# Weights cast from f32 in two passes instead of one, five ring slots, and decay rows split ahead of the in-projection

## The chip, the cores and the metric

The kernel runs on the 8 NeuronCores of one Trainium2 chip. Each core works on one batch element and has its own copy of every input; the cores exchange nothing. The metric is device time in microseconds of the slowest core, lower is better. The engines are PE (TensorE, matrix products), DVE (VectorE), ACT (ScalarE), POOL (GpSimd) and SP (SyncE, which here only issues transfers). Transfers run on 16 DMA engines a core; a transfer issued by POOL goes through the software queue (q0), one issued by SP through the hardware queue (q1). Only POOL's transfers convert a type on the way, here f32 in HBM to bf16 in SBUF; these are called casts below.

## What is computed

A trunk of two layers over x of shape (8, 2048, 1024). Layer 1 is a Mamba-2 mixer (SSD) and a gated FFN with a short convolution; layer 2 is sliding-window attention with 16 query and 4 key heads and another such FFN. Cut to what matters:

```python
def reference(x, positions, ...):
    h = rms_norm(x, a_norm)
    z, xBC, dt = split(h @ in_proj)                  # 1024 -> 2048 + 4096 + 32
    xs, B, C = split(silu(causal_dwconv(xBC)))
    dt = softplus(dt + dt_bias); A = -exp(A_log)     # decay of 32 heads
    y = ssd_chunked(xs, dt, A, B, C) + xs * D
    x = x + group_rms_norm(y * silu(z)) @ out_proj   # 2048 -> 1024
    x = x + conv_ffn(x, layer 1)                     # 1024 -> 2 x 2816 -> 1024
    k, v = split(rms_norm(x) @ w_kv)                 # rotary on k
    x = x + sliding_window_sink_attention(q(x), k, v) @ w_o
    return x + conv_ffn(x, layer 2)
```

Every weight is f32 in HBM; the products are made in bf16.

## The kernel before

The 2048 tokens are four blocks of 512. For each block the kernel runs the mixer, its out-projection, FFN 1 (called l = 0), attention and FFN 2 (l = 1); it weaves stages of neighbouring blocks together. After block 0's mixer alone (`mixer_steps(0)`, `mixer_out(0)`) the order is: FFN 1 of block 0 with mixer 1; attention 0 with out-projection 1; FFN 2 of block 0, then FFN 1 of block 1, both beside mixer 2; attention 1 with out-projection 2; FFN 2 of block 1, then FFN 1 of block 2, beside mixer 3; and so on. `weave` merges lists of steps by their costs, and `Builder.schedule` then sets each engine's fixed order from modelled costs, by program order among what is ready. On the chip every engine and every issuing queue runs in that order and waits for semaphores.

Weights come in tiles of 128 x 2048 elements (0.524 MB in bf16): 33 for the mixer (one small tile for dt, three for each of 8 groups, 8 for the out-projection) and 76 for the rest (33 for each FFN, 10 for attention). Two rings in SBUF hold them, `mring` for the mixer and `fring` for the rest, each of 4 slots. `Ring.upto` issues the fill of a slot when the tile four places before it is freed. In block 0's pass (`first`) a fill is a cast from `w32`, issued by POOL; when the tile is first used, `Ring.get` issues a write-back of the slot to `w16` from SP, and the slot can be filled again only when the products and the write-back are done with it. In all later passes a fill is a load from `w16`, issued by SP. `Ring.gate` holds single fills back: entries 1 to 3 of `mring` until block 0's x is in, entries 0 to 3 of `fring` until groups 4 to 7 of mixer 0 are projected.

The mixer's decay is made in `dt1` (a running sum `e` by head, in tile Eb) and `dt3`: `split3` cuts `e` and `a3` into three bf16 parts each, in AHl and AHs, by eight DVE operations; both are written to HBM (`al_scr`, `as_scr`) and read back as rows of SR and SL (`rows(g)`), whose product `seg` gives the decay matrix of a group. Without the rows of group 0 its `seg` can't run, and PE's order can't go on. `dt3` stands here, beside the six product steps of group 0's in-projection:

```python
if g == 0:
    side = [(300.0, dt2), (300.0, dt3)]
...
    S += weave(inproj(g), [(800.0, lambda: None)] + side)
```

The weave puts it behind the fifth of the six. POOL also runs the state decay of the scan (`stmp = prevF * cdec`), four times a group.

Of the kernel before, what the change touches and what calls it, by code (L numbers as in the profile page):

```python
# [9 lines left out]
F32 = mybir.dt.float32  # L10
BF16 = mybir.dt.bfloat16
I32 = mybir.dt.int32
AF = mybir.ActivationFunctionType
# [5 lines left out]
TB = 512  # L19
# [592 lines left out]
class Ring:  # L612
# [17 lines left out]

    def add(self, key, tile, first):
        self.pos[key] = len(self.plan)
        self.plan.append((key, tile, first))

    def upto(self, i):
        while self.issued <= min(i, len(self.plan) - 1):
            j = self.issued
            _, tile, first = self.plan[j]
            slot = j % self.nslot
            if first:  # L640
                n = 768 if tile == 0 else SLOT
                o = self.K.dma("pool", self.buf[:, slot, 0:n], self.w32[tile][:, 0:n], f"{self.name}c{slot}")
                if j in self.gate:
                    o.deps.append(self.gate[j])
                    self.gate[j].signal = True
            else:
                n = 768 if tile == 0 else SLOT
                o = self.K.dma("sp", self.buf[:, slot, 0:n], self.w16[tile][:, 0:n], f"{self.name}{slot}")
                o.deps.append(self.written[tile])
            self.issued += 1  # L650

    def get(self, key):
        self.upto(self.low + self.nslot - 1)
        j = self.pos[key]
        _, tile, first = self.plan[j]
        slot = j % self.nslot
        assert j < self.issued and j >= self.low
        if first and tile not in self.written:
            n = 768 if tile == 0 else SLOT
            self.written[tile] = self.K.dma("sp", self.w16[tile][:, 0:n], self.buf[:, slot, 0:n], f"{self.name}w{slot}")  # L660
            self.written[tile].signal = True
        return self.buf[:, slot, :]
# [40 lines left out]
def build(dumps=()):  # L703
# [38 lines left out]
    written = {}  # L742
    mring = Ring(K, "mw", 4, w32_d, w16_d, written)
    fring = Ring(K, "fw", 4, w32_d, w16_d, written)
    ybuf = K.sb("ybuf", [128, 16, TB], BF16)
# [8 lines left out]
    Er = K.sb("Er", [128, 4, TB], BF16)  # L754
    Eb = K.sb("Eb", [128, 2, 512], BF16)
    Wt = K.sb("Wt", [128, 4, 512], BF16)
# [4 lines left out]
    stmp = K.sb("stmp", [128, 256], F32)  # L761
    AHl = K.sb("AHl", [96, TB], BF16)
    AHs = K.sb("AHs", [96, TB], BF16)
    eAb = K.sb("eAb", [96, TB], BF16)
    Ssb = K.sb("Ssb", [96, TB], F32)
    tokS = K.sb("tokS", [128, 4, 64], F32)
# [44 lines left out]
    for b in range(NBLK):  # L811
        for key in M_TILES:
            mring.add((b,) + key, TILE[key], b == 0)
    for key in A_TILES:
        mring.add((NBLK - 1,) + key, TILE[key], False)

    def f_plan(b, keys):
        for key in keys:
            fring.add((b,) + key, TILE[key], b == 0)
    for b in range(NBLK - 1):  # L820
# [82 lines left out]

    scratch = {}

    def flat(x, n):
# [14 lines left out]
    def mixer_steps(b):  # L921
# [17 lines left out]
        def dt1():  # L939
# [12 lines left out]
            def fbuf(x):  # L952
                v = x[:].rearrange("p a n -> p (a n)").bitcast(F32)[0:96, :]
                return [v[:, k:k + TB] for k in range(0, v.shape[1], TB)]
            e, d3, a3, r1, r2 = fbuf(Eb)[:1] + fbuf(Wt) + fbuf(Cs)
            sb = b % 2
# [3 lines left out]
            for t in range(4):  # L960
                sl = slice(t * 128, (t + 1) * 128)
                K.add("dve", (lambda en, sl=sl: en.tensor_tensor_scan(e[:, sl], onesf[0:96, :], a3[:, sl], 0.0, OP.mult, OP.add)),
                      [onesf[0:96, :], a3[:, sl]], [e[:, sl]], cost=400.0)
            K.act(eAb[:], e, AF.Exp)
            scratch[b, "er"] = K.dma("sp", er_d[sb], eAb[:], f"erw{sb}")
            if b >= 2:
# [7 lines left out]
            for t in range(4):  # L974
                sl = slice(t * 128, (t + 1) * 128)
                K.act(Ssb[:, sl], e[:, sl], AF.Exp, bias=e[:, t * 128 + 127:t * 128 + 128], scale=-1.0)
            K.tt(Ssb[:], Ssb[:], d3, OP.mult)

            def toks():
                bk = b_x() if solo else b_in()  # L980
                for t in range(4):
                    for k, src in ((0, Ssb[:]), (1, e)):
                        K.mm(ps[:, bk, t * 64 + 32 * k:t * 64 + 32 * k + 32], src[:, t * 128:(t + 1) * 128], selh)
# [4 lines left out]
        def dt3():  # L988
            e, a3, r1, r2 = scratch[b, "late"]
            sb = b % 2  # L990
            split3(AHl, e, r1)
            scratch[b, "al"] = K.dma("sp", al_d[sb], AHl[:], f"alw{sb}")
            split3(AHs, a3, r2)
            scratch[b, "as"] = K.dma("sp", as_d[sb], AHs[:], f"asw{sb}")
            for nm in ("al", "as"):
# [40 lines left out]
        def inproj(g):  # L1036
            out = []
            for i in range(6):
                def f(i=i):
# [5 lines left out]
                    if i % 2:  # L1045
                        mring.free(key)
                    if b == 0 and i == 5 and 4 <= g < 8:
                        last = K.all_ops[-1]
                        last.signal = True
                        fring.gate[g - 4] = last  # L1050
                        xload(1, g - 4).deps.append(last)
                    if i >= 4:
# [144 lines left out]
        for g in range(9):  # L1197
            side = ssd(g - 1) if g >= 1 else []
            if g == 0:
                side = [(300.0, dt2), (300.0, dt3)]  # L1200
            if g >= 2:
# [3 lines left out]
            if g < 8:  # L1205
                S += weave(inproj(g), [(800.0, lambda: None)] + side)
            else:
                S += side
# [440 lines left out]

    K.emit([f"out{tl}" for tl in range(4)] + [f"{r}w{i}" for r in ("mw", "fw") for i in range(4)])  # L1650
    return K, {}
# [74 lines left out]
```

How the kernel before makes its waits and increments, by code:

```python
        def run(eng, e):  # L522
            waited = {}
            nw = 0
            for op in self.ops[eng]:
                need = {}
                for d in op.deps:
                    dc = d.count
                    if need.get(d.semkey, 0) < dc:
                        need[d.semkey] = dc
                for k, v in need.items():
                    if waited.get(k, 0) < v:
                        e.wait_ge(sems[k], v)
                        waited[k] = v
                        nw += 1
                ins = op.fn(e)
                if op.signal:
                    ins.then_inc(sems[op.semkey], op.inc)
            if eng == "sp":
                for k in final_waits:
                    if k in cnt:
                        e.wait_ge(sems[k], cnt[k])
            stats[eng] = (len(self.ops[eng]), nw)
```

## Time and profile before

| | us |
|---|---|
| median of 3 runs | 2047.75 |
| lowest, highest | 2037.93, 2244.34 |
| profiled execution | 2035.03 |
| its span on the slowest core | 2034.0 |
| spans of the 8 cores | 2000.2 to 2034.0 |

The span runs from the first to the last instruction of a core. The profile's rows are of that slowest core, with times from the span's start. A DMA share is the mean busy share of the core's 16 DMA engines; PEclk is the granted clock of TensorE, with 1 for 2.4 GHz.

### The profile page before, as it was taken

Reading aid. Unit: us, or ns where it says so; the run is one execution under the profiler, and the core shown is the slowest. Engines: PE = TensorE matmul, PEld = TensorE weight load, DVE = VectorE, ACT = ScalarE, POOL = GpSimd, SP = SyncE. Lnnn points to the kernel's source line nnn. Section 1 sums busy time; section 2 is a strip of 40 time slices with the busy share of each in tenths; the row PEclk is TensorE's granted clock in tenths of the full one; section 3 lists DMA queues with packets and bytes.
Section 4 is the critical chain, followed back from the end, with each engine's and each line's share of the span. In section 5 each row is a group of like instructions: output and inputs, shape, how many; then the busy total and the mean of one; then the engine's idle time right before and its main releaser. Section 6 shows DMA issues by size and latency. Waiting matters only on the chain.

```text
span 2034.0 us, 34214 instructions; the slowest of 8 cores (2000.2 to 2034.0 us)
## 1 busy us (share of the span) xinstructions
PE 1850.5 (91%) x10024; PEld 823.4 (40%) x10024; DVE 1393.1 (68%) x2384; ACT 1191.9 (59%) x2140; POOL 204.5 (10%) x325
## 2 busy tenths in 40 slices
PE   5787798989888899999999999999999998989999
PEld 3333343434433343444443444444443344433344
DVE  6787477977666675587785776688776656774362
ACT  4688556756767464556577665576476643665330
POOL 1122001122120011000101000000102000020000
PEclk9889899999899999999999999999999999999999
DMA  9879778978556999945432544644423343443344
GB/s 221 195 175 214 188 150 199 211 186 218 144 156 154 221 210 216 280 151 151 156 116 76 162 162 158 203 154 139 148 84 104 128 154 118 145 125 104 118 152 156
DMA packets 111062, 330.59 MB, mean 163 GB/s; under 512 B 14752, under 2 KB 33312, under 8 KB 110880
## 3 DMA queue, kind: packets, MB, share of 16 engines
q1 hardware_dynamic: 95184, 271.56, 40.7%
q0 software_dynamic: 15696, 56.83, 18.1%
q8 instruction: 86, 1.41, 0.3%
q14 instruction: 96, 0.79, 0.1%
HBM read 318.78 MB, written 66.39 MB: 189 GB/s over the span
## 4 chain that ended last, share of the span: by engine, by line
PE 74%; DMA 11%; ACT 5%; issue 5%; DVE 4%; SPq 1%; POOL 0%; DVEq 0%; ACTq 0%; POOLq 0%
PE ps_ps L353 67%; PE ps_ps L366 6%; DMA sb_ring_fw<-w 5%; PE ps_ps L373 2%; DMA sb_ring_mw<-w 2%; DMA w<-sb_ring_fw 1%; DMA al_scr<-sb_AHl 1%; ACT sb_facc L391 1%; DMA sb_SL<-as_scr 1%; DMA sb_facc<-pos 1%; DVE sb_macc L417 1%; SPq L429 1%; DVE sb_uF L406 1%; ACT sb_macc L391 1%; DVE sb_hF L406 0%
## 5 line engine op out<-in xcount | busy, mean ns | idle before, releaser
L353 PE MATMUL ps_ps<-sb_hF,sb_ring_fw 128*128 128x512 bf16 x2464 | 578.8, 382 | 16.0 <-DMA sb_ring_fw<-w 9.7
L353 PE MATMUL ps_ps<-sb_hM,sb_ring_mw 128*128 128x512 bf16 (+1 forms) x1568 | 395.0, 389 | 24.6 <-DVE sb_macc L417 9.1
L353 PE MATMUL ps_ps<-sb_ring_fw,sb_uF 128*128 128x512 bf16 (+1 forms) x1696 | 394.8, 376 | 11.2 <-DVE sb_uF L406 4.6
L353 PEld LDWEIGHTS ps_ps<-sb_hF,sb_ring_fw 128*128 128x128 bf16 x2464 | 235.7, 98 | 298.6 <-issue 37.7
L417 DVE SCALAR_TENSOR_TENSOR sb_facc<-ps_ps,sb_cst,sb_facc 128x511 f32<-128x511 f32 (+2 forms) x400 | 295.9, 745 | 18.3 <-PE ps_ps L353 1.4
L391 ACT ACTIVATE sb_facc<-ps_ps,sb_cst 128x512 f32<-128x512 f32 x213 | 162.7, 766 | 167.8 <-PE ps_ps L353 156.1
L417 DVE SCALAR_TENSOR_TENSOR sb_macc<-ps_ps,sb_cst,sb_macc 128x511 f32<-128x511 f32 (+1 forms) x336 | 247.6, 743 | 12.7 <-PE ps_ps L353 1.4
L353 PEld LDWEIGHTS ps_ps<-sb_ring_fw,sb_uF 128*128 128x128 bf16 x1696 | 158.1, 98 | 202.9 <-issue 42.0
L353 PEld LDWEIGHTS ps_ps<-sb_hM,sb_ring_mw 128*128 128x128 bf16 (+1 forms) x1568 | 149.6, 100 | 205.0 <-issue 56.3
L406 DVE TENSOR_TENSOR sb_xR<-sb_xR,ps_ps 128x512 f32<-128x512 f32 x128 | 86.6, 684 | 122.9 <-PE ps_ps L353 121.4
L353 PE MATMUL ps_ps<-sb_ring_mw,sb_ybuf 128*128 128x512 bf16 (+1 forms) x608 | 156.1, 388 | 15.5 <-DMA sb_ring_mw<-w 10.3
L406 DVE TENSOR_TENSOR sb_uF<-sb_uF,ps_ps 128x512 bf16<-128x512 bf16 x176 | 117.9, 681 | 69.4 <-PE ps_ps L353 38.1
L391 ACT ACTIVATE sb_macc<-ps_ps,sb_cst 128x512 f32<-128x512 f32 x119 | 91.6, 771 | 103.0 <-PE ps_ps L353 92.0
L406 POOL TENSOR_TENSOR sb_stmp<-sb_prevF,sb_cdec 128x256 f32<-128x256 f32 x112 | 75.6, 675 | 577.1 <-DVE sb_prevF L406 437.0
L391 ACT ACTIVATE sb_prevB<-sb_prevF 128x256 bf16<-128x256 f32 x128 | 52.7, 412 | 118.9 <-PE ps_ps L366 50.0
L398 ACT ACTIVATE sb_uF<-sb_facc 128x512 bf16<-128x512 f32 x176 | 96.7, 619 | 25.7 <-DVE sb_facc L417 23.4
L353 PEld LDWEIGHTS ps_ps<-sb_ring_mw,sb_ybuf 128*128 128x128 bf16 x608 | 57.0, 100 | 92.0 <-issue 42.7
L391 ACT ACT_TABLE_LOAD x51 | 65.4, 1283 | 36.1 <-PE ps_ps L366 24.6
L406 DVE TENSOR_TENSOR sb_prevF<-sb_stmp,ps_ps 128x256 f32<-128x256 f32 x112 | 46.5, 415 | 58.0 <-PE ps_ps L353 51.6
L429 POOL DMA_DIRECT2D sb_ring_fw<-w x76 | 42.2, 555 | 399.6 <-PE ps_ps L353 350.6
L398 ACT ACT_TABLE_LOAD x49 | 62.9, 1283 | 32.0 <-DVE sb_facc L417 17.9
L353 PE MATMUL ps_ps<-sb_hM,sb_ring_fw 128*128 128x512 bf16 x352 | 78.0, 385 | 1.6 <-DVE sb_hM L406 1.6
(219 smaller groups left out, 2309.0 us busy)
## 6 DMA issues: line engine op xcount, KB each, us to landing
sb_ring_fw<-w SPq DMA_DIRECT2D x218, 512.0 KB, 3.8
sb_ring_mw<-w SPq DMA_DIRECT2D x106, 512.0 KB, 5.0
sb_ring_fw<-w POOLq DMA_DIRECT2D x76, 512.0 KB, 9.8
w<-sb_ring_fw SPq DMA_DIRECT2D x76, 512.0 KB, 8.7
sb_ring_mw<-w POOLq DMA_DIRECT2D x32, 512.0 KB, 9.5
w<-sb_ring_mw SPq DMA_DIRECT2D x32, 512.0 KB, 8.0
sb_Er<-er_scr SPq DMA_DIRECT2D x28, 512.0 KB, 8.2
sb_xR<-x SPq DMA_DIRECT2D x16, 512.0 KB, 7.8
```

Of the source, the lines that this page charges most:

```text
L353: return self.add("pe", lambda e: e.matmul(out, lhsT, rhs, start=start, stop=stop), [lhsT, rhs] + ([] if start else [out]), [out], cost=ma ...
L366: ins = e.matmul(out, lhsT, rhs, start=start, stop=stop)
L373: return self.add("pe", lambda e: e.transpose(out, in_, ident), [in_, ident], [out], cost=250.0 if _f32(in_) else 80.0)
L391: return self.add("act", lambda e: e.activation(out, in_, func, **kw), rd, wr, cost=c, tab=TABLE.get(func, 0))
L398: ins = e.activation(out, in_, func)
L406: return self.add(eng, lambda e: e.tensor_tensor(out, in0, in1, op), [in0, in1], [out], cost=c)
L417: return self.add("dve", lambda e: e.scalar_tensor_tensor(out, in0, scalar, in1, op0, op1), rd, [out], cost=190.0 + 1.1 * _n(out))
L429: return self.add(queue, lambda e: e.dma_start(out=out, in_=in_), [in_], [out], dma_sem=sem, cost=900.0 if queue == "pool" else 60.0, lat= ...
```

## The change

The flag `first` of a ring entry becomes the number of its pass. A fill is now a cast in passes 0 and 1 (blocks 0 and 1) and a load from `w16` from pass 2 on; the write-back is made in pass 1 instead of pass 0. Both rings get a fifth slot of 4 KB a partition. To make room, five buffers go: AHl, AHs, eAb and Ssb become views of CBb, Btok, xE and xtok, which the groups of the scan use later, and `e` lies in mln instead of Eb. The gates on `fring`'s first entries and on block 1's x move from groups 4 to 7 to groups 2 to 5; there is still a gate for entries 0 to 3 only. `dt3` moves ahead of the first product step of group 0's in-projection.

```diff
     def upto(self, i):
...
-            if first:
+            if npass < 2:
                 n = 768 if tile == 0 else SLOT
                 o = self.K.dma("pool", self.buf[:, slot, 0:n], self.w32[tile][:, 0:n], f"{self.name}c{slot}")
...
     def get(self, key):
...
-        if first and tile not in self.written:
+        if npass == 1 and tile not in self.written:
             n = 768 if tile == 0 else SLOT
             self.written[tile] = self.K.dma("sp", self.w16[tile][:, 0:n], self.buf[:, slot, 0:n], f"{self.name}w{slot}")
...
-    mring = Ring(K, "mw", 4, w32_d, w16_d, written)
-    fring = Ring(K, "fw", 4, w32_d, w16_d, written)
+    mring = Ring(K, "mw", 5, w32_d, w16_d, written)
+    fring = Ring(K, "fw", 5, w32_d, w16_d, written)
...
-    Eb = K.sb("Eb", [128, 2, 512], BF16)
...
-    AHl = K.sb("AHl", [96, TB], BF16)
-    AHs = K.sb("AHs", [96, TB], BF16)
-    eAb = K.sb("eAb", [96, TB], BF16)
-    Ssb = K.sb("Ssb", [96, TB], F32)
...
-            mring.add((b,) + key, TILE[key], b == 0)
+            mring.add((b,) + key, TILE[key], b)
...
-            fring.add((b,) + key, TILE[key], b == 0)
+            fring.add((b,) + key, TILE[key], b)
...
+    AHl = CBb[0:96, :]
+    AHs = Btok[0:96].rearrange("p a n -> p (a n)")
+    eAb = xE[0:96, 0:2, :].rearrange("p a n -> p (a n)")
+    Ssb = xtok[0:96].rearrange("p a n -> p (a n)").bitcast(F32)
...
-            e, d3, a3, r1, r2 = fbuf(Eb)[:1] + fbuf(Wt) + fbuf(Cs)
+            e, d3, a3, r1, r2 = [mln[0:96, :]] + fbuf(Wt) + fbuf(Cs)
...
-                    if b == 0 and i == 5 and 4 <= g < 8:
+                    if b == 0 and i == 5 and 2 <= g < 6:
                         last = K.all_ops[-1]
                         last.signal = True
-                        fring.gate[g - 4] = last
-                        xload(1, g - 4).deps.append(last)
+                        fring.gate[g - 2] = last
+                        xload(1, g - 2).deps.append(last)
...
-                side = [(300.0, dt2), (300.0, dt3)]
+                side = [(300.0, dt2)]
...
-                S += weave(inproj(g), [(800.0, lambda: None)] + side)
+                S += weave(inproj(g), ([(1.0, dt3)] if g == 0 else []) + [(800.0, lambda: None)] + side)
```

## Rows read from the trace of the kernel before

**Rows 1.** The page's busy shares of the engines, and its 40 slices in tenths.

```profile
PE 1850.5 (91%) x10024; PEld 823.4 (40%) x10024; DVE 1393.1 (68%) x2384; ACT 1191.9 (59%) x2140; POOL 204.5 (10%) x325
...
PE   5787798989888899999999999999999998989999
...
DMA  9879778978556999945432544644423343443344
```

**Rows 2.** Windows by stage: length, busy time by engine, granted clock, DMA share, GB/s.

```profile
21.00:197.00 176.00, 134.82 (x796) 60.32 (x797) 139.05 (x253) 133.42 (x227) 37.75 (x65) 0.91 0.88 199
197.00:256.50 59.50, 44.90 (x272) 21.70 (x270) 29.11 (x44) 32.59 (x62) 5.46 (x9) 0.82 0.75 181
256.50:500.00 243.50, 225.31 (x1254) 101.55 (x1254) 194.62 (x365) 152.43 (x281) 34.84 (x61) 0.96 0.83 195
636.00:845.00 209.00, 189.02 (x990) 84.81 (x991) 136.11 (x242) 109.11 (x204) 25.43 (x46) 0.98 0.95 224
845.00:1030.00 185.00, 180.78 (x1038) 83.22 (x1037) 144.85 (x259) 113.94 (x216) 14.77 (x31) 1.00 0.50 163
1030.00:1127.00 97.00, 87.30 (x487) 34.66 (x485) 65.59 (x94) 68.28 (x111) 10.47 (x5) 0.98 0.31 103
1127.00:1313.00 186.00, 181.52 (x987) 84.31 (x988) 134.72 (x241) 111.30 (x211) 9.81 (x17) 1.00 0.53 171
```

**Rows 3.** DMA queues and issues (count, KB each, median us to landing), 636 to 845.

```profile
q0 software_dynamic: 4559, 16.58, 51.5%
q1 hardware_dynamic: 11376, 30.11, 43.3%
...
w<-sb_ring_fw SPq DMA_DIRECT2D x32, 512.0 KB, 11.6
sb_ring_fw<-w POOLq DMA_DIRECT2D x29, 512.0 KB, 10.9
```

**Rows 4.** DMA queues and issues, 845 to 1030.

```profile
q1 hardware_dynamic: 10080, 29.90, 49.8%
...
sb_ring_fw<-w SPq DMA_DIRECT2D x34, 512.0 KB, 4.0
```

**Rows 5.** The chain that ended last: start, length in us, what.

```profile
43.31 13.70 DMA al_scr<-sb_AHl
62.40 12.86 DMA sb_SL<-as_scr
...
289.00 8.31 DMA al_scr<-sb_AHl
300.61 5.96 DMA as_scr<-sb_AHs
307.54 2.31 DMA sb_SL<-as_scr
```

**Rows 6.** Windows, 56 to 88.

```profile
56.00:88.00 32.00, 23.09 (x125) 9.41 (x124) 18.25 (x33) 16.80 (x27) 5.60 (x8) 0.84 0.82 198
```

**Rows 7.** Timeline of PE: start, us, instruction, idle time before it and its releaser.

```profile
196.43 2.72 PE L353 MATMUL ps_ps<-sb_ring_mw,sb_ybuf 128*128 128x512 bf16 x6 [5.71 <-DMA sb_ring_mw<-w]
...
309.98 0.61 PE L366 MATMUL ps_ps<-sb_SR,sb_SL 47*128 47x512 bf16 x2 [8.27 <-DMA sb_SL<-as_scr]
```

**Rows 8.** Timeline of all engines, 0 to 60.

```profile
14.65 1.59 POOL L429 DMA_DIRECT2D sb_ring_mw<-w  x3 [12.38 <-DMA sb_xR<-x]
...
29.13 0.41 DVE L421 CAST sb_AHl<-sb_Eb 96x512 bf16<-96x512 f32 x1
...
45.72 0.60 ACT L391 ACTIVATE sb_CBb<-ps_ps 128x512 bf16<-128x512 f32 x1
```

**Rows 9.** DMA issues, 256.5 to 500.

```profile
w<-sb_ring_fw SPq DMA_DIRECT2D x29, 512.0 KB, 7.4
sb_ring_mw<-w SPq DMA_DIRECT2D x24, 512.0 KB, 7.8
```

**Rows 10.** DMA issues, 1127 to 1313.

```profile
sb_ring_fw<-w SPq DMA_DIRECT2D x33, 512.0 KB, 4.1
```

More of the change, by code:

```diff
@@ L629, in __init__, with add @@
         self.gate = {}
-    def add(self, key, tile, first):
+    def add(self, key, tile, npass):
         self.pos[key] = len(self.plan)
-        self.plan.append((key, tile, first))
+        self.plan.append((key, tile, npass))
     def upto(self, i):
@@ L637, in upto @@
             j = self.issued
-            _, tile, first = self.plan[j]
+            _, tile, npass = self.plan[j]
             slot = j % self.nslot
-            if first:
+            if npass < 2:
                 n = 768 if tile == 0 else SLOT
@@ L654, in get @@
         j = self.pos[key]
-        _, tile, first = self.plan[j]
+        _, tile, npass = self.plan[j]
         slot = j % self.nslot
         assert j < self.issued and j >= self.low
-        if first and tile not in self.written:
+        if npass == 1 and tile not in self.written:
             n = 768 if tile == 0 else SLOT
@@ L812, in build @@
         for key in M_TILES:
-            mring.add((b,) + key, TILE[key], b == 0)
+            mring.add((b,) + key, TILE[key], b)
     for key in A_TILES:
-        mring.add((NBLK - 1,) + key, TILE[key], False)
+        mring.add((NBLK - 1,) + key, TILE[key], NBLK - 1)
     def f_plan(b, keys):
         for key in keys:
-            fring.add((b,) + key, TILE[key], b == 0)
+            fring.add((b,) + key, TILE[key], b)
     for b in range(NBLK - 1):
@@ L963, in dt1 @@
                       [onesf[0:96, :], a3[:, sl]], [e[:, sl]], cost=400.0)
-            K.act(eAb[:], e, AF.Exp)
-            scratch[b, "er"] = K.dma("sp", er_d[sb], eAb[:], f"erw{sb}")
+            K.act(eAb, e, AF.Exp)
+            scratch[b, "er"] = K.dma("sp", er_d[sb], eAb, f"erw{sb}")
             if b >= 2:
@@ L976, in dt1 @@
                 K.act(Ssb[:, sl], e[:, sl], AF.Exp, bias=e[:, t * 128 + 127:t * 128 + 128], scale=-1.0)
-            K.tt(Ssb[:], Ssb[:], d3, OP.mult)
+            K.tt(Ssb, Ssb, d3, OP.mult)
             def toks():
@@ L981, in toks @@
                 for t in range(4):
-                    for k, src in ((0, Ssb[:]), (1, e)):
+                    for k, src in ((0, Ssb), (1, e)):
                         K.mm(ps[:, bk, t * 64 + 32 * k:t * 64 + 32 * k + 32], src[:, t * 128:(t + 1) * 128], selh)
@@ L991, in dt3 @@
             split3(AHl, e, r1)
-            scratch[b, "al"] = K.dma("sp", al_d[sb], AHl[:], f"alw{sb}")
+            scratch[b, "al"] = K.dma("sp", al_d[sb], AHl, f"alw{sb}")
             split3(AHs, a3, r2)
-            scratch[b, "as"] = K.dma("sp", as_d[sb], AHs[:], f"asw{sb}")
+            scratch[b, "as"] = K.dma("sp", as_d[sb], AHs, f"asw{sb}")
             for nm in ("al", "as"):
@@ L1648, in build @@
     FL.run(ffn_steps(NBLK - 1, 1))
-    K.emit([f"out{tl}" for tl in range(4)] + [f"{r}w{i}" for r in ("mw", "fw") for i in range(4)])
+    K.emit([f"out{tl}" for tl in range(4)] + [f"{r}w{i}" for r in ("mw", "fw") for i in range(5)])
     return K, {}
```

## The prediction

> **What bounds the kernel now.** I read the busy shares first. PE is busy 91% of the span and no other engine above 68%, but the slices show two halves: the first 17 of 40 hold nearly all of PE's holes, and in the same slices the 16 DMA engines stand at 5 to 9 tenths, mostly 7 and more; from slice 18 on PE is full and DMA near half [rows 1]. So this is a PE kernel whose first part is disturbed, and the question for each stage is whether DMA, DVE with ACT, or PE ends last there.
>
> I then cut the span into stages by the products on PE: block 0's mixer alone (21 to 197 us), its out-projection and the norms (197 to 256.5), FFN of block 0 with mixer 1 (256.5 to 500), the second FFN of block 0 with the first half of mixer 2 (636 to 845), the first FFN of block 1 with the other half (845 to 1030), attention 1 (1030 to 1127), and the second FFN of block 1 with the first half of mixer 3 (1127 to 1313) [rows 2]. Two of them do the same work on PE: 636 to 845 has 990 products, 1127 to 1313 has 987. The first runs on weights that are cast and written back, at a DMA share of 0.95, in 209 us; the other on bf16 copies, at 0.53, in 186 us. That pair is a measurement made by the kernel itself: cast plus write-back over one FFN costs 23 us, and it shows that these stages stop gaining at a DMA share near 0.95.
>
> The mixer alone is different. DVE is busy 139.05 of its 176 us and ACT 133.42, so DVE alone leaves 37 us to be had there, whatever DMA does.
>
> **What one tile costs the DMA engines.** In 636 to 845 the software queue, which carries only casts, takes 51.5% of 209 us for 16.58 MB of bf16; a tile is 0.524 MB, so a cast takes 3.40 us of all 16 engines. The other queue takes 43.3% for 30.11 MB: 1.58 us a tile, load or write-back [rows 3]; in 845 to 1030 it is 1.61 [rows 4]. I use 3.4 and 1.6. So on a first pass the change takes off 1.6 us a tile (the write-back), and on a second it adds 3.4 (a cast for a load, +1.8, and a write-back, +1.6). Both passes hold the 33 mixer tiles and the 76 others. DMA time grows by 109 x 1.8 = 196 us in all; what matters is where.
>
> **The change, part by part.**
>
> Mixer 0 and its out-projection (21 to 256.5). The decay rows come first. `e` is ready when the split of AHl begins at 29.13 [rows 8], but AHl is written only at 43.31, because convolutions stand between in DVE's order; the write takes 13.70 us to land, and the last SL load 12.86 [rows 5]. Around this, in 56 to 88, DVE works 18.25 of 32 us, 57%, against 79% over the whole mixer [rows 2, 6]. With `dt3` first, its eight DVE operations go ahead of the convolutions, so the writes leave about 10 us earlier. I take 11 us of DVE's 13.75 idle as won. The first conv then waits for about 4 us of split, which is inside what is won. The out-projection waits 5.71 us for a cast [rows 7]; without 33 write-backs I take all of it. Other slot waits: 3 us. Against it: gates exist for ring entries 1 to 3 alone, so entry 4 of both rings, which the fifth slot puts at the front of POOL's queue, runs at the start beside the loads of x. That is 2 x 3.4 us of DMA ahead of a chain whose gated casts leave at 14.65 [rows 8]; between 0 and 7 us, taken as 5. Also, CBb now holds AHl, so the copy at 45.72 [rows 8] waits for the AHl write, in front of everything behind it on ACT; issued at 33 with the old 13.70 us it lands at 47: 1 to 2 us, inside the rounding. Sum: -11 - 6 - 3 + 5 = -15, ends -30 (most of DVE's 37) and +3.
>
> FFN 0 with mixer 1 (256.5 to 500). The share of 0.83 is 202 us. The 29 write-backs go (-46), the 24 loads of mixer tiles become casts with write-backs (+82) [rows 9]: 238 us, 0.98 of the stage, and above 0.95, where it would need 250. The decay rows give something back: PE stood 8.27 us at 309.98 for the SL load, behind AHl and AHs writes of 8.31 and 5.96 us [rows 5, 7], and these now stand ahead of the group's products in the order. POOL now carries both rings' casts in one queue, with mixer 1's state decay behind them; a cast that waits for its slot holds the others. I take +2, ends -8 and +10.
>
> Second FFN of block 0 (636 to 845). 32 write-backs go: 199 - 51 = 147 us of DMA, for a stage that PE does in 186 us. It falls to the twin's time, with 2 us for casts landing later than loads: -21, ends -23 and -10.
>
> First FFN of block 1 and attention 1 (845 to 1127). 92 us of DMA plus 34 tiles x 3.4 = 208 us in a stage of 185 [rows 4]; at 0.95 that is 219, 34 us over. The ring is full when it begins, and five tiles at 185/33 = 5.6 us are 28 us of work, of which a landing of 10.9 us [rows 3] and a few us of queue must stay; so about 14 us of the lag is hidden and the last of it runs into attention, which has a DMA share of 0.31 [rows 2] and takes ten such tiles. 34 - 14 + 1 = +21. Ends: 0 if the ring hides everything, +37 if nothing.
>
> Second FFN of block 1 (1127 to 1313). 99 us plus 33 x 3.4 = 211 us in 186 [rows 2, 10]. It starts like its twin: the four wo tiles hold the ring to the end of attention, the fifth slot lets one tile in. The twin paid 23 us with 199 us of DMA; 12 us more, less about as much for the fifth slot: +23, ends +8 and +36.
>
> Everything after 1313 reads bf16 copies as before, and a fifth slot finds PE full: 0. The freed buffers and POOL's 109 extra issues cost nothing where a share of 10% [rows 1] leaves it idle.
>
> Sum: -15 + 2 - 21 + 21 + 23 = +10.
>
> One rule of the Trainium skill speaks for a better end. The row first: in 636 to 845 the two queues moved 16.58 MB of casts, which are 33.2 MB read as f32, and 30.11 MB, 63.3 MB in 209 us, 303 GB/s at a busy share of 0.95 [rows 2, 3]. DMA: Bandwidth & Descriptors, Specifications, gives the HBM side about 358 GB/s a core. By that figure the 65.6 MB of the first FFN of block 1 would be an estimated 183 us and fit into its 185, the second FFN of block 1 would fit too, and the sum would be -34. The trace does not agree: its engines are full at 303.
>
> **Rivals.**
>
> First, slower: the saturated stages pay in full. Place: both FFNs of block 1 and FFN 0. For it: the twin's 23 us are what a ring left uncovered at a share of 0.95, and nothing in the rows shows a ring that hides more. It decides once the demand passes 0.95 of the stage and stays there longer than the ring is deep. Price: +34 and +36 (211/0.95 = 222 against 186), +7 for FFN 0, +3 in attention, -21, and -10 for the beginning: +49.
>
> Second, faster: the engines serve more than 0.95 shows, as the rule above would have it, or the ring hides the lag, so that both FFNs of block 1 cost 0; -15 + 2 - 21 gives -34. For it: with four slots the twin may have waited on the round of cast and write-back, 10.9 + 11.6 us [rows 3], against 4 x 5.6 = 22; then a fifth slot ends the wait. Against it: the share of 0.95 itself.
>
> Third, the first pass doesn't get faster, though its write-backs are gone: the start loses 7 us to the two ungated casts, the decay rows still land late behind them, and DVE, not DMA, sets the pace. 0 for the beginning, +8 for FFN 0: 0 + 8 - 21 + 21 + 23 = +31.
>
> **How the numbers follow.** The profiled execution took 2035.03 us (span 2034.0 and 1.03 around it), 12.7 below the median 2047.75; the lowest run is 2037.93. I set the change on 2040, the mean of these three. Forecast: 2050, chance 0.52, own range 2030 to 2067. First rival: 2089, chance 0.17. Second: 2006, chance 0.15. Third: 2071, chance 0.12. The remaining 0.04 are lost orders of instructions, either way. The range 2008 to 2088 leaves out half of the first and half of the second rival. Two per cent, about what a measurement of this kernel tells from no change, is 41 us: below 1999 lies a second rival with a better beginning, 0.12 with the ends of the terms; above 2081 the first, 0.17; 0.71 between.
>
> **What would show it.** In the profile after: casts on POOL's queue 218 instead of 109 in all, write-backs as many as before but from the second pass; a DMA share in the mixer alone near 0.65 instead of 0.88; the SL load before 60 us instead of 75; the second FFN of block 0 as fast as its twin was; and in both FFNs of block 1 a share above 0.9 with PE waiting for ring tiles, where it now waits for nothing. If PE does not wait there, the second rival holds; if they last 215 us and more, the first. I would be wrong altogether if FFN 0 lost far more than 10 us, for then the shared POOL queue is a cost that no row of before could show.

## The result, and the profile after

| | before | after |
|---|---|---|
| median of 12 runs, us | 2036.66 | 2023.03 |
| profiled execution, us | 2035.03 | 2015.09 |
| its span on the slowest core, us | 2034.0 | 2014.0 |
| spans of the 8 cores, us | 2000.2 to 2034.0 | 1987.5 to 2014.0 |

The ratio is 0.993, 95% interval 0.9902 to 0.9958: 0.7% faster, where +0.5% was forecast. The time lies in the range of 2008 to 2088, under the 2030 to 2067 of the forecast itself; the sign is wrong. Disturbed runs are left out of the ratio, here and below, and of e2 only one run is left.

The page of the changed kernel, in order: the busy share of PE, the 40 slices of PE and of the DMA engines in tenths, the HBM total, and issues by count, KB and median us to landing.

```profile
PE 1826.7 (91%) x9831; PEld 824.7 (41%) x10024; DVE 1388.5 (69%) x2384; ACT 1197.6 (59%) x2144; POOL 259.5 (13%) x434
...
PE   4878798999898999899899998899988898999999
...
DMA  7785698999546769999984999944422443433344
...
HBM read 375.60 MB, written 66.39 MB: 219 GB/s over the span
...
sb_ring_fw<-w POOLq DMA_DIRECT2D x152, 512.0 KB, 10.0
w<-sb_ring_fw SPq DMA_DIRECT2D x76, 512.0 KB, 14.1
sb_ring_mw<-w POOLq DMA_DIRECT2D x64, 512.0 KB, 8.7
w<-sb_ring_mw SPq DMA_DIRECT2D x32, 512.0 KB, 9.4
```

Casts are issued 152 + 64 times, with the two of the small dt tile 218, as said; write-backs as often as before. HBM reads are 57 MB more than before's 318.78, which is 109 tiles of 0.524 MB: a second load in bf16 has become a second one in f32, twice as large. Against [rows 1] the slices show the exchange: DMA has fallen in four of the first five slices and in 14 and 15, and two of PE's four 8s in 11 to 14 have become 9; from slice 16 to 26, where block 1 runs, DMA stands at 9 but for attention, and PE has new 8s.

Stages of the changed kernel on core 6, with the columns of [rows 2]: mixer 0 with its out-projection, FFN 0 with mixer 1, second FFN of block 0, first FFN of block 1, attention 1, second FFN of block 1.

```profile
28.60:241.80 213.20, 168.92 (x1047) 79.89 (x1068) 169.47 (x297) 167.71 (x291) 44.58 (x78) 0.94 0.71 136
241.80:485.00 243.20, 224.88 (x1241) 102.86 (x1267) 197.61 (x368) 153.48 (x283) 47.97 (x88) 0.97 0.92 183
609.40:799.50 190.10, 183.67 (x963) 86.56 (x981) 133.14 (x237) 108.42 (x203) 29.38 (x54) 0.97 0.79 160
799.50:985.00 185.50, 171.93 (x924) 78.09 (x941) 136.35 (x251) 104.91 (x193) 30.08 (x59) 0.96 1.00 231
985.00:1099.80 114.80, 103.66 (x601) 41.98 (x609) 77.20 (x112) 87.15 (x147) 18.14 (x20) 1.00 0.67 172
1099.80:1291.00 191.20, 181.02 (x953) 84.43 (x973) 128.39 (x234) 105.31 (x196) 24.13 (x45) 0.98 1.01 230
```

The front is quicker: mixer 0 with its out-projection took 235.5 us on before's slowest core (21 to 256.5), now 213.2. The second FFN of block 0 takes 190 instead of 209 us. In 185 us of the first FFN of block 1 before had done 1037 weight loads on PE [rows 2], and the changed kernel 941; the rest runs into attention, which is 17.8 us longer (114.8 against 97). The second FFN of block 1, 186 us before, has 191. In both the DMA share is 1.00 or more (a transfer counts where it begins, so a window can pass 1), above the 0.95 that the prediction took for a ceiling. Core 6 lacks 193 of its 10024 product records; its weight loads are complete.

Since cores differ by 1 to 2%, stages are compared below as medians of the eight cores of the profiled execution. Marks are the start of the first weight product (PE's product for dt) in mixers 0, 1 and 3, and the last output write of blocks 0 and 1.

| stage, us | before | after | difference | for equal work | predicted |
|---|---|---|---|---|---|
| start, to mixer 0's dt product | 21.7 | 27.8 | +6 | +6 | +5 |
| mixer 0, to mixer 1's dt product | 232.1 | 207.0 | -25 | -25 | -20 |
| FFN 0, attention 0, second FFN of block 0 | 576.0 | 552.5 | -24 | -18 | -19 |
| first FFN of block 1 and attention 1 | 283.4 | 301.0 | +18 | +12 | +21 |
| second FFN of block 1 | 178.5 | 184.5 | +6 | +4 | +23 |
| rest | 726.4 | 723.0 | -3 | -1 | 0 |
| whole span | 2021.2 | 1996.8 | -24 | | +10 |

An output write doesn't stand at the same place of PE's order in both kernels. When block 0's last one is issued, PE has started 4010 products before and some 3976 after (medians of the six cores with all records). A product takes about 0.18 us (1038 in 185 us, [rows 2]), so about 6 us of block 0's gain is work that now falls into block 1; at block 1's last output it is 2 us. The column for equal work is the difference less these, an estimate.

The metric takes the slowest core and all runs, and the profiled execution after was its kernel's quickest: its median core took 1996.8 us, where the nine executions in the ratio have 2006.0 in the median. So 24 us between core medians stand beside 14 between the medians of runs, and of the stages after some 9 us in all are too good.

### The profile page after: what moved, and what is told of

The parts are those of the page before. It is cut to its first block, busy times and chain, and to the rows that moved or that the text cites. A ratio compares the mean times of both kernels' runs of the same rounds, so it can differ in the third digit from the quotient of the medians.

```text
span 2014.0 us, 34053 instructions; the slowest of 8 cores (1987.5 to 2014.0 us)
## 1 busy us (share of the span) xinstructions
PE 1826.7 (91%) x9831; PEld 824.7 (41%) x10024; DVE 1388.5 (69%) x2384; ACT 1197.6 (59%) x2144; POOL 259.5 (13%) x434
## 4 chain that ended last, share of the span: by engine, by line
PE 70%; DMA 13%; issue 6%; DVE 5%; ACT 5%; SPq 0%; POOL 0%; DVEq 0%; ACTq 0%; POOLq 0%
PE ps_ps L353 63%; PE ps_ps L366 5%; DMA w<-sb_ring_fw 4%; DMA sb_ring_fw<-w 2%; DMA sb_ring_mw<-w 2%; PE ps_ps L373 2%; DMA out<-sb_xR 1%; ACT sb_facc L391 1%; DMA sb_Er<-er_scr 1%; DMA sb_xR<-x 1%; DVE sb_macc L417 1%; DMA sb_facc<-pos 1%; ACT sb_macc L391 1%; DVE sb_uF L406 1%; DVE sb_facc L417 1%
## 5 line engine op out<-in xcount | busy, mean ns | idle before, releaser
L353 PE MATMUL ps_ps<-sb_hF,sb_ring_fw 128*128 128x512 bf16 x2394 | 569.4, 381 | 9.9 <-DVE sb_facc L417 2.6
L417 DVE SCALAR_TENSOR_TENSOR sb_macc<-ps_ps,sb_cst,sb_macc 128x511 f32<-128x511 f32 (+1 forms) x336 | 248.1, 744 | 13.8 <-DVE sb_facc L406 0.7
L429 POOL DMA_DIRECT2D sb_ring_fw<-w x152 | 83.3, 548 | 634.8 <-PE ps_ps L353 538.6
L353 PE MATMUL ps_ps<-sb_ring_mw,sb_ybuf 128*128 128x512 bf16 (+1 forms) x593 | 148.5, 377 | 7.6 <-DMA sb_ring_mw<-w 2.7
L398 ACT ACTIVATE sb_uF<-sb_facc 128x512 bf16<-128x512 f32 x176 | 96.7, 618 | 24.9 <-DVE sb_facc L417 21.6
```

The source lines that it names most:

```text
L353: return self.add("pe", lambda e: e.matmul(out, lhsT, rhs, start=start, stop=stop), [lhsT, rhs] + ([] if start else [out]), [out], cost=ma ...
L398: ins = e.activation(out, in_, func)
L417: return self.add("dve", lambda e: e.scalar_tensor_tensor(out, in0, scalar, in1, op0, op1), rd, [out], cost=190.0 + 1.1 * _n(out))
L429: return self.add(queue, lambda e: e.dma_start(out=out, in_=in_), [in_], [out], dma_sem=sem, cost=900.0 if queue == "pool" else 60.0, lat= ...
```

## The experiments

Two accounts of the -0.7% stand against each other. By one, the rows ahead and the fifth slot, which the prediction held for small, gain, and casting twice loses. By the other, casting twice relieves block 0 by more than block 1 pays, and slots and rows only help it. The twelve kernels ran on three chips, e1 to e4, e5 to e8 and e9 to e12, each time beside the kernel before, whose median core took 2024, 2017 and 2020 us there: a few us between rows of different groups say nothing, the ratios are free of that. Medians of the eight cores of one profiled execution, us; "twice" names the tiles cast in two passes:

| kernel | twice | slots | rows ahead | block 0 out | block 1 | rest | span | ratio (95%) |
|---|---|---|---|---|---|---|---|---|
| before | none | 4 | no | 831.5 | 461.8 | 726.4 | 2021.2 | 1 |
| e1 | none | 4 | yes | 812.4 | 463.3 | 724.7 | 2000.8 | 0.9874 (0.9833 to 0.9914) |
| e2 | all | 4 | no | 803.0 | 518.0 | 719.9 | 2043.8 | none |
| e3 | none | 5 | no | 812.9 | 468.3 | 722.0 | 2002.5 | 0.9892 (0.9846 to 0.9939) |
| e4 | all | 4 | yes | 795.9 | 517.7 | 721.5 | 2037.7 | 1.0039 (1.0022 to 1.0057) |
| e5 | none | 5 | yes | 788.0 | 469.2 | 724.3 | 1982.2 | 0.9845 (0.9801 to 0.989) |
| e6, gates | none | 5 | yes | 790.0 | 468.6 | 725.1 | 1983.2 | 0.986 (0.9839 to 0.9881) |
| after | all | 5 | yes | 788.8 | 488.1 | 723.0 | 1996.8 | 0.993 (0.9902 to 0.9958) |
| e7, gates | all | 5 | yes | 788.2 | 486.2 | 722.0 | 1996.0 | 0.9915 (0.9884 to 0.9946) |
| e8, gates | two thirds | 5 | yes | 774.5 | 471.6 | 720.8 | 1966.9 | 0.9775 (0.9716 to 0.9833) |
| e9 | mixer | 5 | yes | 843.2 | 469.2 | 720.0 | 2034.5 | 1.0111 (1.0075 to 1.0148) |
| e10 | rest | 5 | yes | 786.7 | 488.5 | 723.0 | 2001.8 | 0.9929 (0.9905 to 0.9953) |
| e11, gates | one third | 5 | yes | 782.2 | 469.6 | 721.2 | 1972.8 | 0.9788 (0.9759 to 0.9817) |
| e12 | two thirds | 5 | yes | 781.5 | 469.7 | 720.2 | 1972.7 | 0.9792 (0.9754 to 0.983) |

Block 0 is the time of its last output, block 1 the time from there to its own. The builder's order of products shifts with the transfers (mixer 1's dt product stands 32 products earlier in e1, e5 and e6 than before and after), so across such kernels only these sums are compared. They too hold moved work: at block 0's last output PE has started about 4010 products in e1, 4004 in e3, e5 and e6, 3980 in after and in e7 to e12, and 3960 in e2 and e4. At 0.18 us a product, up to 9 us between "block 0 out" and "block 1" is no gain and no loss.

**e1: the decay rows ahead, alone**, in the kernel before.

```diff
-                side = [(300.0, dt2), (300.0, dt3)]
+                side = [(300.0, dt2)]
...
-                S += weave(inproj(g), [(800.0, lambda: None)] + side)
+                S += weave(inproj(g), ([(1.0, dt3)] if g == 0 else []) + [(800.0, lambda: None)] + side)
```

> The kernel before with dt3 alone moved ahead of the in-projection. Theory (each part acts through DMA time by stage and through the order of the decay rows): mixer 0 gets 8 to 12 us shorter, the 8 us wait of PE for SL in FFN 0 with mixer 1 goes, all else as before: 10 to 18 us off in all. Rival (the rows are late because their transfers land late, not because they are issued late): under 4 us off.

Measured: 0.9874, 19 us earlier at the end of block 0, nothing anywhere else. That is more than the 10 to 18 us expected (25 between the medians of runs). The prediction had -11 for mixer 0 and the 8.27 us of FFN 0 as partly offset. The rows alone are worth the whole of both.

**e2: two passes, alone**, with four slots and the old place of `dt3`.

```diff
-            if first:
+            if npass < 2:
...
-        if first and tile not in self.written:
+        if npass == 1 and tile not in self.written:
```

> The kernel before with casts in two passes and the write-back in the second, four slots, dt3 where it was. Theory: mixer 0 about 8 us shorter, second FFN of block 0 about 15 us shorter, but first FFN of block 1 some 25 us and second FFN of block 1 some 20 us longer than before, because four slots hide little of a DMA share near 1: 10 to 35 us slower in all. Rival (the depth of the ring doesn't matter): the same stage lengths as in the changed kernel, within 5 us, and a total within 8 us of before.

Measured: a single run, 2048.8 us, so it has no interval. Its core medians say -28 us at the end of block 0 and +56 in block 1: 23 us slower than before, as expected. For equal work it is about -19 and +40.

**e3: five slots, alone** (with the buffers that make room for them): the changed kernel with casts in one pass, the old place of `dt3` and the old gates.

```diff
-            if npass < 2:
+            if npass < 1:
...
-        if npass == 1 and tile not in self.written:
+        if npass == 0 and tile not in self.written:
...
-                    if b == 0 and i == 5 and 2 <= g < 6:
+                    if b == 0 and i == 5 and 4 <= g < 8:
...
```

> The changed kernel with cast and write-back both in the first pass as before, dt3 and the gates at their old places: what is left of the change is the fifth slot and the buffers that it lies in. Theory: the start loses 6 us to the two ungated casts, the second FFN of block 0 gains 5 to 10 us, the rest stays: 0 to 8 us off. Rival (the fifth slot is the whole gain): 14 us off or more.

Measured: 0.9892, 20 us between the medians of runs in the ratio, where 0 to 8 was expected. The fifth slot (with its buffers, which no run takes apart from it) gains 19 us in block 0, although its start is 6 us later, gives 6 back in block 1, where nothing lacked a tile, and gains 4 in the rest. Why block 1 loses 6 was not found. The prediction had costed the slot only as a help in block 1.

**e4: the changed kernel with four slots.**

```diff
-    mring = Ring(K, "mw", 5, w32_d, w16_d, written)
-    fring = Ring(K, "fw", 5, w32_d, w16_d, written)
+    mring = Ring(K, "mw", 4, w32_d, w16_d, written)
+    fring = Ring(K, "fw", 4, w32_d, w16_d, written)
```

> The changed kernel with four slots in both rings. Theory: the start is 6 us shorter than in the changed kernel, the two FFNs of block 1 together 15 to 30 us longer: 10 to 25 us slower than the changed kernel, so at or above the kernel before. Rival (depth doesn't matter): 6 us faster than the changed kernel, from the start alone.

Measured: 1.0039. Against e1, which differs from it by the two passes, the gates' place and the buffers that are views, the first FFN of block 1 with attention takes 316.4 instead of 283.5 us (+33), the second FFN 201.0 instead of 179.6 (+21); e2 against before, the two passes alone, gives the same +32 and +21. For equal work that is about +22 and +17. Its two FFNs of block 1 on its slowest core, windows, and then PE's waits in the second (total us, times, longest) and the second's ring transfers:

```profile
798.40:1010.00 211.60, 192.52 (x1040) 84.82 (x1039) 147.85 (x267) 119.78 (x215) 34.88 (x64) 0.96 0.99 223
...
1117.80:1324.20 206.40, 189.96 (x979) 85.58 (x980) 134.21 (x242) 108.37 (x201) 25.13 (x46) 0.96 0.98 229
```

```profile
PE ps_ps L353 <- DMA sb_ring_fw<-w: 11.2, 7, 3.0
```

```profile
w<-sb_ring_fw SPq DMA_DIRECT2D x32, 512.0 KB, 12.9
sb_ring_fw<-w POOLq DMA_DIRECT2D x29, 512.0 KB, 10.6
...
sb_ring_fw<-w SPq DMA_DIRECT2D x3, 512.0 KB, 7.3
```

So 0.95 was no ceiling with four slots either: the engines go to 0.98 and 0.99. Here PE waits for ring tiles, as the prediction had said it would; with five slots it hardly does (4.3 us, twice, in the same stage after).

**e5: the changed kernel with casts and write-backs in the first pass alone.**

```diff
-            if npass < 2:
+            if npass < 1:
...
-        if npass == 1 and tile not in self.written:
+        if npass == 0 and tile not in self.written:
```

> The changed kernel with cast and write-back both in the first pass: five slots, dt3 ahead and the earlier gates stay, the second pass of casts goes. Theory (the rows ahead and the fifth slot each gain by themselves, the second pass of casts costs): the gains of the two single runs nearly add, 2.0 to 2.6 per cent off before, 1990 to 1998 us; the FFNs of block 1 as fast as before, mixer 0 some 8 us longer than in the changed kernel. Rival (the pieces gain only together, since fewer write-backs make room for the rows): no better than the changed kernel, 2020 us.

Measured: 0.9845, faster than the changed kernel (0.993), though short of the 2.0 to 2.6 per cent expected: by ratio the 1.3% of e1 and the 1.1% of e3 don't quite add. Block 0 ends at 788.0 against 788.8: with five slots and the rows ahead, the second cast gives block 0 nothing. Block 1 is 19 us shorter without it, some 5 of them moved work. The same pair on one chip and with the fifth entries gated, e6 and e7, gives 790.0 and 788.2, and 18 us in block 1. Its second FFN of block 0, as a window, still runs at a share of 0.98, where the changed kernel has 0.79 and is 12 us shorter (for 22 weight loads less); the relief is real, and is paid back elsewhere:

```profile
600.10:802.30 202.20, 190.86 (x1004) 88.20 (x1003) 137.98 (x245) 110.48 (x206) 27.53 (x49) 0.97 0.98 227
```

**e6 and e7: gates for the fifth entries**, in e5 and in the changed kernel; the first products then start at 21.6 us instead of 27.7.

```diff
-    for j in range(1, 4):
+    for j in range(1, 5):
...
-                    if b == 0 and i == 5 and 2 <= g < 6:
+                    if b == 0 and i == 5 and 2 <= g < 7:
...
```

> As e5_one_pass, and the fifth entry of each ring is gated too (the mixer's until x is in, the other's until group 6 is projected). Theory (the two ungated casts delay x): the products of dt begin 6 us earlier and the total is 4 to 6 us below e5_one_pass. Rival (the early cast saves later what it costs at the start): within 2 us of e5_one_pass.

> The changed kernel with the fifth entry of each ring gated too. Theory: 4 to 6 us below the changed kernel, all of it before the first product. Rival: within 2 us of it.

Measured: 0.986 beside e5's 0.9845, and 0.9915 beside 0.993, as the rivals had it. The 6 us of the start are gone by the end of block 0 (790.0 against 788.0, and 788.2 against 788.8). The two casts that no gate holds may be work that has to be done before FFN 0 anyway; that was not tried.

**e8: every third tile early**, with gates: a third of the in-projection and FFN tiles, and the ten of attention, are written back in the first pass and loaded from then on.

```diff
+EARLY = {TILE[k] for k in A_TILES} | {TILE[k] for k in TILE if k[0] in ("in", "fin", "fdn") and TILE[k] % 3 == 0}
...
-            if npass < 2:
+            if npass < (1 if tile in EARLY else 2):
...
-        if npass == 1 and tile not in self.written:
+        if npass == (0 if tile in EARLY else 1) and tile not in self.written:
```

> As e7_gate_fifth, but every third tile of the in-projection and of the FFNs, and all ten of attention, are written back in the first pass and loaded in the second. Theory (the DMA share of 1.0 in the two FFNs of block 1 is what they lose): their share falls below 0.9 and first FFN of block 1 with attention 1 gains about 14 us, second FFN of block 1 about 6, mixer 0 loses 3: 12 to 18 us below e7_gate_fifth. Rival (those stages lose to late landings of casts, not to the share): under 6 us.

Measured: 0.9775, the best of all, 1979.95 us beside 2029.28, and 28 us below e7, where 12 to 18 was expected. Windows of its two FFNs of block 1 and attention between them:

```profile
783.00:973.00 190.00, 185.47 (x1050) 85.25 (x1049) 147.76 (x265) 120.22 (x223) 25.30 (x49) 0.99 0.86 221
973.00:1072.80 99.80, 87.03 (x503) 34.98 (x501) 69.76 (x98) 70.73 (x115) 13.93 (x10) 1.00 0.35 100
1072.80:1254.60 181.80, 180.07 (x970) 83.90 (x970) 130.35 (x233) 105.93 (x199) 19.48 (x35) 0.99 0.87 226
```

At 0.86 PE does 1049 weight loads in 190 us at a granted clock of 0.99, near the pace of before (1037 in 185). Block 1 takes 471.6 us, 10 more than before instead of 26 (some 7 of either are moved work), and block 0 ends 14 us earlier than in the changed kernel. Against e7 the two stretches of block 1 gain 9 and 6 us, where 14 and 6 were expected. The surplus is in block 0: from mixer 1's dt product to its last output it is 544.2 against 555.5 us, which the theory did not have.

**e9 and e10: which tiles pay.** Without gates, and with e8's two conditions, the 76 tiles of FFN and attention are early in e9, the 33 of the mixer in e10.

```diff
+EARLY = {TILE[k] for k in F_TILES}      # e9
+EARLY = {TILE[k] for k in M_TILES}      # e10
```

> The changed kernel with its 33 mixer tiles cast in two passes as before, but the 76 other tiles cast and written back in the first pass alone. Theory: a stage pays when its transfers need more than its length. FFN 0 with mixer 1 then has its own write-backs (202 us of 16 engines as in the kernel before) and the casts and write-backs of 24 mixer tiles (+82), 284 us in a stage of 243; the stretch from mixer 1's dt product to the last output of block 0 goes from 557 us (one pass for all tiles) to 590 to 600, the FFNs of block 1 stay at 290 and 180, and the total is about 2037 us, 1.004 of the kernel before. Rival: only a second cast of the FFN tiles costs anything, and this is as fast as one pass for all, 0.985.

> The other half: the 33 mixer tiles cast and written back in the first pass alone, the 76 others cast in two passes. Theory: FFN 0 with mixer 1 needs 202 - 46 = 156 us of the engines in 243, so the stretch to the last output of block 0 takes about 545 us (553 in the changed kernel); the beginning with mixer 0 gains nothing from late write-backs (207 us, as with one pass for all); the FFNs of block 1 pay as in the changed kernel, 301 and 184.5. Total about 2010 us, 0.988. Rival: the beginning needs the write-backs gone, +10 there, and the total equals the changed kernel's, 0.993.

Measured: 1.0111 and 0.9929. In e9 the end of block 0 moves from 788.0 (e5) to 843.2, more than the 33 to 43 us of the theory; block 1 is e5's to 0.1 us. On core 2 of e9, 245 to 500: PE's largest wait by releaser, the DMA issues, and its longest single wait with what DVE did before it.

```profile
PE ps_ps L354 <- DVE sb_prevF L407: 16.3, 4, 10.1
```

```profile
sb_ring_fw<-w POOLq DMA_DIRECT2D x26, 512.0 KB, 12.6
w<-sb_ring_fw SPq DMA_DIRECT2D x25, 512.0 KB, 21.2
sb_ring_mw<-w POOLq DMA_DIRECT2D x23, 512.0 KB, 11.5
w<-sb_ring_mw SPq DMA_DIRECT2D x22, 512.0 KB, 24.8
sb_Er<-er_scr SPq DMA_DIRECT2D x8, 512.0 KB, 23.3
```

```profile
313.37 0.69 DVE L407 TENSOR_TENSOR sb_Cs<-sb_Er,sb_BCb 128x1024 bf16<-128x1024 bf16 x1 [11.26 <-DMA sb_Er<-er_scr]
313.98 0.41 DVE L407 TENSOR_TENSOR sb_prevF<-sb_stmp,ps_ps 128x256 f32<-128x256 f32 x1
...
314.54 0.59 PE L354 MATMUL ps_ps<-sb_BCb 128*128 128x128 bf16 x4 [10.08 <-DVE sb_prevF L407]
```

Two rings of casts and two of write-backs meet in FFN 0. A write-back lands 21 to 25 us after its issue and holds its slot so long; a load of the scan's rows Er in a median of 23.3 us. PE's largest wait is for the scan's state, prevF. In its longest case POOL's casts are not the cause: the state decay was made at 301.06, and prevF stood in DVE's order behind a product that waited 11.26 us for Er. On the eight cores DVE waits 7 to 22 us in this stretch for Er, and prevF at most 7.0 us for POOL's decay. So late landings, in a stage that the engines fill, are what PE meets here. In e10 the mixer's second cast is left out, and against the changed kernel, whose order has as many products before mixer 1's mark, mixer 0 takes 219.6 instead of 207.0 us, and the stretch from there to block 0's last output 539.5 instead of 552.5. What mixer 0 gains by late write-backs FFN 0 pays back. The theory's saving in e10 did not come: it had taken mixer 0 to gain nothing from late write-backs, and the rival had the total right.

**e11: the shares turned round**, two thirds early and one third twice (`% 3 != 0`), with gates. **e12: e8 without gates.**

> As the version that writes every third tile back early, with the shares turned round: two of three in-projection and FFN tiles, and all attention tiles, are cast and written back in the first pass, one of three in the second. Theory: the second FFN of block 0 again needs 182 of its 186 us of the engines, and the total lies between one third (0.9775) and one pass for all (0.9845 to 0.986): 0.981. Rival: any spread does, and the result is that of one third, 0.9775; or the gain of one third came from the attention tiles alone, with the same result.

> The changed kernel with every third in-projection and FFN tile and all attention tiles written back in the first pass, and without the gates on the fifth ring entries. Theory: the 6 us that the two ungated casts cost at the start come back later, as with one pass for all; total as with gates, 0.9775 to 0.979. Rival: in a version whose mixer 0 has less to transfer they don't come back: 0.981.

Measured: 0.9788 and 0.9792, both within e8's interval, by 6 us of core median behind it. How large the early share should be is not settled between a third and two thirds, nor whether e8's gates are worth 6 us. What is settled is that a spread beats the changed kernel, by 24 to 30 us of core median in all three, and one pass for all: e8 beats e6, with the same gates on the same chip, by 16 us, and their intervals don't overlap. Those of e11 and e12 lie below e6's too. All three overlap the interval of e5.

## Why the prediction was wrong

**The step that failed** is the term for the second FFN of block 1, "The twin paid 23 us with 199 us of DMA; 12 us more, less about as much for the fifth slot: +23". It measured +6, which is 17 of the 34 us between the forecast's +10 and the -24 of core medians; with +6 in its place the sum is -7, the right sign. With four slots the stage measured +21 (e4 against e1), not 23 + 12; the fifth slot takes 15 off that, near the "about as much" of the prediction. So what failed is "12 us more": that part of the price doesn't exist. Two errors lie under it. The first is the count of tiles. DMA queues and issues of the changed kernel in the two FFNs of block 1, core 6, 799.5 to 985 and 1099.8 to 1291, with the columns of [rows 3]:

```profile
q0 software_dynamic: 4435, 16.19, 56.6%
q1 hardware_dynamic: 9453, 26.54, 43.1%
...
w<-sb_ring_fw SPq DMA_DIRECT2D x30, 512.0 KB, 16.1
sb_ring_fw<-w POOLq DMA_DIRECT2D x30, 512.0 KB, 11.2
```

```profile
q0 software_dynamic: 4381, 15.91, 55.3%
q1 hardware_dynamic: 10407, 27.76, 45.1%
...
w<-sb_ring_fw SPq DMA_DIRECT2D x31, 512.0 KB, 14.3
sb_ring_fw<-w POOLq DMA_DIRECT2D x28, 512.0 KB, 12.8
...
sb_ring_fw<-w SPq DMA_DIRECT2D x3, 512.0 KB, 9.6
```

The prediction put 33 casts with as many write-backs into the second of these stages, 211 us of all engines. The rows have 28 casts, 31 write-backs and three fills that are already the next pass's loads: 191.2 x 1.01 = 193 us. With four slots it is 29, 32 and 3 (e4), and the twin itself has 29 and 32 [rows 3]. The other casts are fetched in the stage before, attention, where the share is 0.67 here. So the stage asks for no more than its twin did, and with four slots it paid no more. What the fifth slot does is read by the median of eight cores: the engines' work inside the stage falls from 198 us (e4) to 186, and the share rises from 0.98 to 1.01. (In the first FFN the 30 casts are those of 185.5 us, in which PE did not finish it; with attention 1 there are 43, where 34 and ten were said.)

The second error is the ceiling. That a stage "stops gaining at a DMA share near 0.95" was read off one core, the slowest, which shows the lowest share of the eight. In the same execution before, the same stage on core 7, as a window and by queue:

```profile
618.90:812.10 193.20, 183.82 (x986) 84.31 (x986) 133.80 (x242) 108.40 (x202) 25.93 (x46) 0.99 1.00 241
```

```profile
q0 software_dynamic: 4477, 16.25, 52.9%
q1 hardware_dynamic: 11415, 30.02, 46.3%
```

On the eight cores of before the stage took 193 to 209 us at 0.95 to 1.00 (median 201 and 0.98). So the twin's 23 us was the price of the slowest core as well; between medians and for equal work it is about 17, and so is that of four slots in e4.

DMA: Bandwidth & Descriptors of the Trainium skill, Specifications, had spoken for this better end with about 358 GB/s a core. The measurement moves towards it and stops short: at a share of 1.00 the first FFN of block 1 moved 2 x 16.19 + 26.54 = 58.9 MB in 185.5 us, 318 GB/s, against 303 at 0.95 before. Core 7 of before had 2 x 16.25 + 30.02 = 62.5 MB in 193.2 us, 324 GB/s.

**First FFN of block 1 and attention: +21, measured +18.** The mechanism is right: 33 with four slots (e4 against e1), of which the fifth hides 15; predicted were 34 and 14. That the sizes agree so well is in part luck: some 11 and 6 us of the 33 and 18 are moved work, and 5 to 7 us of the 18 five slots pay with a single pass too (e3, e5 and e6 against before, by the same marks). And the wait that PE shows is another than "PE waiting for ring tiles". PE's waits of the changed kernel in 799.5 to 985, then the timelines of POOL, DVE and PE around the longest:

```profile
PE ps_ps L353 <- DVE sb_prevF L406: 8.1, 2, 5.0
PE ps_ps L373 <- ACT sb_xtok L391: 2.0, 1, 2.0
PE ps_ps L353 <- DMA sb_ring_fw<-w: 1.3, 2, 1.1
```

```profile
825.00 0.53 POOL L429 DMA_DIRECT2D sb_ring_fw<-w  x1 [3.75 <-PE ps_ps L353]
837.34 0.53 POOL L429 DMA_DIRECT2D sb_ring_fw<-w  x1 [11.81 <-DMA w<-sb_ring_fw]
837.88 0.62 POOL L406 TENSOR_TENSOR sb_stmp<-sb_prevF,sb_cdec 128x256 f32<-128x256 f32 x1
838.68 0.42 DVE L406 TENSOR_TENSOR sb_prevF<-sb_stmp,ps_ps 128x256 f32<-128x256 f32 x1 [5.70 <-POOL sb_stmp L406]
```

```profile
839.25 0.37 PE L353 MATMUL ps_ps<-sb_xE,sb_Btok 128*128 128x256 bf16 x1 [5.00 <-DVE sb_prevF L406]
```

POOL stands 11.81 us at a cast whose slot is still being written back; the state decay behind it comes at 837.88, and PE gets prevF 5.00 us late. All eight cores show it: prevF waits 5.6 to 13.8 us in this stage for POOL's decay. The prediction named this queue for FFN 0 and costed it at a few us there; it counts in block 1. (The prevF wait in FFN 0 after, 7.9 us, is another: DVE waits 9.14 us for Er there.) Whether this queue or the lag of the tiles costs more was not tried apart. The rest of the lag is pace: on the six cores with all records the mean product took about 183 ns in this window, against 175 before, 5% more. Part of it is the clock, 0.96 against 1.00 on core 6 (1 is 2.4 GHz). One stretch at the lower level, 1.2 GHz, begins within the wait of 5.00 us, as the window 837.3 to 844.1 shows:

```profile
837.30:844.10 6.80, 4.85 (x19) 1.84 (x20) 4.78 (x9) 2.97 (x6) 3.22 (x5) 0.50 1.06 311
```

**The beginning: -15, measured -19.** The casts without gates cost 6 us (5 said). The decay rows did what was said, with more effect. Timeline of the changed kernel:

```profile
2.80 0.54 POOL L429 DMA_DIRECT2D sb_ring_fw<-w  x1
...
22.60 1.58 POOL L429 DMA_DIRECT2D sb_ring_mw<-w  x3 [19.27 <-DMA sb_xR<-x]
...
36.05 0.41 DVE L421 CAST sb_CBb<-sb_mln 96x512 bf16<-96x512 f32 x1
```

The gated casts leave at 22.60 instead of 14.65 [rows 8], because x lands later. The split begins at 36.05, 7 us later than before, yet mixer 0 is 25 us shorter. PE's wait for SL in mixer 0 ends at 65.12 instead of 75 us; under 60 was said. The 9 us for waits that end with the write-backs are no gain of the whole: against e10, mixer 0 gains 13 by them, and block 0 ends no earlier (788.8, 786.7). The DMA share from 28.6 to 180 is 0.76, not 0.65.

**FFN 0 to the end of block 0: +2 - 21, measured -24.** The second FFN of block 0 lost its ring waits and came near its twin, as said. FFN 0 held at a share of 0.92 (0.98 said), and the SL stall of 8.27 us [rows 7] is gone. That +2 took this gain for eaten by the casts; with five slots it was not. The stage has not much room left: in e9, which adds the write-backs of the FFN tiles to it, block 0 ends 54 us later than in the changed kernel.

**After 1313: 0, measured -3,** of which about 2 are moved work.

**The rivals.** The first, full price in saturated stages, is what four slots pay in the first FFN of block 1 by the marks (33, 34 said), but not in the second (21, 36 said), and the time is far from its +49. The second, a ring that hides the lag, or engines that serve more than 0.95, nearly holds for the second FFN of block 1 and about half for the first. The third is refuted: the first pass is faster. None of them had the larger point, that the change can be taken apart and that the part it is named for is a loss: rows and slots alone give 0.9845, and casting twice on top takes back half.

## What to carry to other kernels

Move transfers only as far as they fit: count, stage by stage, what the engines must carry, leave out the tiles that the ring fetches ahead, and spread what is moved over both passes; here that turned a second cast from a loss of 13 us of core median (e7 against e6) into a gain of 16 (e8 against e6). Read a "ceiling" or a price off all cores of the trace, not off the slowest alone. Before stages of two kernels are compared, count the products up to the mark. When a change bundles parts, price the small ones (an order, a slot) with the same care, in every stage they touch.

## What the hardware showed that was not expected

- The 16 engines stay at a share of 1.00 for a whole FFN and move 312 ((2 x 15.91 + 27.76) / 191.2) to 324 GB/s then, counted at f32 for casts. With four slots the eight cores show 0.95 to 1.00 in such a stage (second FFN of block 0 before, of block 1 in e4), with five 1.00 to 1.02 (second FFN of block 1 after).
- A share of 0.86 costs PE nothing that the waits show (e8, at most 2.3 us for one releaser in the first FFN of block 1); at 1.00 write-backs land in a median of 14 to 16 us (after, FFNs of block 1) instead of 4.9 us (e8, the first of them), and in e9's FFN 0, where two rings write back, in 21 to 25 us.
- In the stage with the full engines the granted clock of core 6 was 0.96 instead of 1.00, and the mean product took about 5% longer on the cores with all records; how much of that is the clock and how much the mix of products was not tried.
- A cast that waits for its slot holds POOL's compute behind it: 11.81 us at the cast, then 5.00 us of PE (after, first FFN of block 1).
- Two casts, 1 MB of bf16, issued at the first microseconds beside the loads of x, go with first products 6 us later; gated, the 6 us are gone (e5 and after against e6 and e7).
